# The prologue of a feed-forward tile, issued inside the up-projection loop of the tile before

### What does this kernel compute?

```python
x = x + o @ w_out                       # o: attention output, 4096 x 1024
h = rms_norm(x, ffn_norm)
u = causal_depthwise_conv(h @ w_up, conv_w, conv_b)   # width 3 over the sequence
gate, val = u[..., :D_FF], u[..., D_FF:]
x = x + (jax.nn.silu(gate) * val) @ w_down
...
return rms_norm(x, final_norm)          # after layer 1 only
```

### What was edited?

The prologue is cut in two functions. `prologue_a` (output projection, residual add, statistics) of tile ti+1 is issued in tile ti at step 4 of the 11 steps of the up-projection loop, `prologue_b` (scaling, transposes) at step 8. The loads of the next tile are issued at step 1 instead of step 2. `p4hT` and the statistics have two buffers; the halo is copied straight from the other `p4hT`. The store and the loads of weights keep their places in the program.

```diff
-            for ti, (t0, T) in enumerate(tiles):
-                nsub = T // 128
-                xb = ti % 2
-                sub0 = t0 // 128
-                if ti == 0:
-                    load_tile(0)
-                for s in range(nsub):
+            def prologue_a(tj):
+                t0_, T_ = tiles[tj]
+                ns_ = T_ // 128
+                xb_ = tj % 2
+                for s in range(ns_):
                     for hf in range(2):
                         for k in range(NK):
                             sc.op("pe", lambda e, s=s, hf=hf, k=k: e.matmul(
                                 psY[hf][:, :], lhsT=oT[:, k, s * 128:(s + 1) * 128], rhs=wo[:, k, hf * 512:(hf + 1) * 512],
                                 start=(k == 0), stop=(k == NK - 1)), reads=[R_oTt, R_wres], writes=[R_Y[hf]])
...
+                rms_rstd(xb_, ns_, 1e-6, 1)
+
+            def prologue_b(tj):
...
+                for s in range(ns_):
                     hbi = s % 2
+                    sc.op("dve", lambda e, s=s, hbi=hbi, xb_=xb_: e.tensor_scalar(
+                        out=hb[hbi][:, :], in0=xin[xb_][:, s, :], scalar1=stats[1][2][:, s:s + 1], scalar2=None, op0=ALU.mult),
+                        reads=[R_x[xb_], R_stat[1]], writes=[R_hb[hbi]])
                     for k in range(NK):
                         sc.op("pe", lambda e, hbi=hbi, k=k: e.transpose(out=psT[:, k, :], in_=hb[hbi][:, k * 128:(k + 1) * 128],
                                                                         identity=self.ident[:, :]),
                               reads=[R_hb[hbi], self.R_const], writes=[R_T])
+                    sc.op("act", lambda e, s=s, hi_=hi_: e.activation(out=hT2[hi_][:, :, 2 + s * 128:2 + (s + 1) * 128], in_=psT[:, :, :], func=AF.Copy),
+                          reads=[R_T], writes=[R_hT2[hi_]])
+
+            load_tile(0)
+            prologue_a(0)
+            prologue_b(0)
+            for ti, (t0, T) in enumerate(tiles):
...
                 for gi in range(NFF // 2):
                     wi = wctr[0] % NWS
                     wctr[0] += 1
                     sc.dma("sp", wup[wi][:, :, :, :, :], self.wup_s[l][:, 2 * gi:2 * gi + 2, :, :, :], sc.dsem("p4wu%d" % wi),
                            reads=self.R_wup[l], writes=[R_wu[wi]])
-                    if gi == 2 and ti + 1 < len(tiles):
+                    if gi == 1 and ti + 1 < len(tiles):
                         load_tile(ti + 1)
+                    if gi == 4 and ti + 1 < len(tiles):
+                        prologue_a(ti + 1)
+                    if gi == 8 and ti + 1 < len(tiles):
+                        prologue_b(ti + 1)
```

More of the change, by code:

```diff
@@ L973, in phase_ffn @@
             R_hb = [sc.res() for _ in range(2)]
[L974 to L977, removed]
+            hT2 = [self.sb(st, "p4hT%d" % i, [128, NK, TM + 2], BF16) for i in range(2)]
+            R_hT2 = [sc.res() for _ in range(2)]
             g = self.sb(st, "p4g", [128, NFF, TM], BF16)
@@ L981, in phase_ffn @@
             R_junk = sc.res()
[L982 to L985, removed]
+            stats = [[self.sb(st, "p4st%d_%d" % (a, b), [128, 4], F32) for b in range(3)] for a in range(2)]
+            R_stat = [sc.res() for _ in range(2)]
             t1 = [[self.sb(st, "p4t1_%d%d" % (a, b), [128, TM], F32) for b in range(2)] for a in range(2)]
@@ L1002, in phase_ffn @@
             R_T = sc.pres()
-            sc.op("dve", lambda e: e.memset(halo[:, :, :], 0.0), writes=[R_halo])
             cwl = lambda j_, ch: self.cw[:, (l * 3 + j_) * 44 + ch:(l * 3 + j_) * 44 + ch + 1]
@@ L1007, in phase_ffn, with rms_rstd @@
             uctr = [0]
-            def rms_rstd(xb, nsub, eps):
+            def rms_rstd(xb, nsub, eps, si_):
+                ssq, rt, rstd = stats[si_]
                 for s in range(nsub):
[L1011 to L1016, removed]
+                    sc.op("act", lambda e, s=s, ssq=ssq: e.activation(out=junk[:, :], in_=xin[xb][:, s, :], func=AF.Square,
+                                                                      accum_out=ssq[:, s:s + 1]),
+                          reads=[R_x[xb]], writes=[R_junk, R_stat[si_]])
+                sc.op("act", lambda e, ssq=ssq, rt=rt: e.activation(out=rt[:, 0:nsub], in_=ssq[:, 0:nsub], func=AF.Sqrt, scale=1.0 / D, bias=eps),
+                      reads=[R_stat[si_]], writes=[R_stat[si_]])
+                sc.op("dve", lambda e, rt=rt, rstd=rstd: e.reciprocal(out=rstd[:, 0:nsub], in_=rt[:, 0:nsub]), reads=[R_stat[si_]], writes=[R_stat[si_]])
             def load_tile(tj):
@@ L1037, in phase_ffn @@
                                 start=(k == 0), stop=(k == NK - 1)), reads=[R_oTt, R_wres], writes=[R_Y[hf]])
[L1038 to L1043, removed]
+                        sc.op("dve", lambda e, s=s, hf=hf, xb_=xb_: e.tensor_tensor(
+                            out=xin[xb_][:, s, hf * 512:(hf + 1) * 512], in0=psY[hf][:, :], in1=xin[xb_][:, s, hf * 512:(hf + 1) * 512], op=ALU.add),
+                            reads=[R_Y[hf], R_x[xb_]], writes=[R_x[xb_]])
+                rms_rstd(xb_, ns_, 1e-6, 1)
+            def prologue_b(tj):
+                t0_, T_ = tiles[tj]
+                ns_ = T_ // 128
+                xb_ = tj % 2
+                hi_ = tj % 2
+                if tj == 0:
+                    sc.op("dve", lambda e: e.memset(hT2[0][:, :, 0:2], 0.0), writes=[R_hT2[0]])
+                else:
+                    Tp = tiles[tj - 1][1]
+                    sc.op("act", lambda e, hi_=hi_, Tp=Tp: e.activation(out=hT2[hi_][:, :, 0:2], in_=hT2[1 - hi_][:, :, Tp:Tp + 2], func=AF.Copy),
+                          reads=[R_hT2[1 - hi_]], writes=[R_hT2[hi_]])
+                for s in range(ns_):
                     hbi = s % 2
-                    sc.op("dve", lambda e, s=s, hbi=hbi, xb=xb: e.tensor_scalar(
-                        out=hb[hbi][:, :], in0=xin[xb][:, s, :], scalar1=rstd[:, s:s + 1], scalar2=None, op0=ALU.mult),
-                        reads=[R_x[xb], R_stat], writes=[R_hb[hbi]])
+                    sc.op("dve", lambda e, s=s, hbi=hbi, xb_=xb_: e.tensor_scalar(
+                        out=hb[hbi][:, :], in0=xin[xb_][:, s, :], scalar1=stats[1][2][:, s:s + 1], scalar2=None, op0=ALU.mult),
+                        reads=[R_x[xb_], R_stat[1]], writes=[R_hb[hbi]])
                     for k in range(NK):
@@ L1051, in phase_ffn @@
                               reads=[R_hb[hbi], self.R_const], writes=[R_T])
-                    sc.op("act", lambda e, s=s: e.activation(out=hT2[:, :, 2 + s * 128:2 + (s + 1) * 128], in_=psT[:, :, :], func=AF.Copy),
-                          reads=[R_T], writes=[R_hT2])
-                sc.op("act", lambda e, T=T: e.activation(out=halo[:, :, :], in_=hT2[:, :, T:T + 2], func=AF.Copy), reads=[R_hT2], writes=[R_halo])
+                    sc.op("act", lambda e, s=s, hi_=hi_: e.activation(out=hT2[hi_][:, :, 2 + s * 128:2 + (s + 1) * 128], in_=psT[:, :, :], func=AF.Copy),
[4 more added lines that the diff above has]
+            for ti, (t0, T) in enumerate(tiles):
+                nsub = T // 128
+                xb = ti % 2
+                sub0 = t0 // 128
+                hti = ti % 2
                 for gi in range(NFF // 2):
@@ L1067, in phase_ffn @@
                             for k in range(NK):
-                                sc.op("pe", lambda e, ui=ui, gv=gv, k=k, wi=wi, jj=jj, T=T: e.matmul(
-                                    psU[ui][gv][:, 0:T + 2], lhsT=wup[wi][:, jj, gv, k, :], rhs=hT2[:, k, 0:T + 2],
-                                    start=(k == 0), stop=(k == NK - 1)), reads=[R_wu[wi], R_hT2], writes=[R_U[ui][gv]])
+                                sc.op("pe", lambda e, ui=ui, gv=gv, k=k, wi=wi, jj=jj, T=T, hti=hti: e.matmul(
+                                    psU[ui][gv][:, 0:T + 2], lhsT=wup[wi][:, jj, gv, k, :], rhs=hT2[hti][:, k, 0:T + 2],
+                                    start=(k == 0), stop=(k == NK - 1)), reads=[R_wu[wi], R_hT2[hti]], writes=[R_U[ui][gv]])
                         for gv in range(2):
@@ L1097, in phase_ffn @@
                 if last:
-                    rms_rstd(xb, nsub, 1e-6)
+                    rms_rstd(xb, nsub, 1e-6, 0)
                     for s in range(nsub):
                         sc.op("dve", lambda e, s=s, xb=xb: e.scalar_tensor_tensor(
-                            out=xin[xb][:, s, :], in0=xin[xb][:, s, :], scalar=rstd[:, s:s + 1], in1=gfin[:, :], op0=ALU.mult, op1=ALU.mult),
-                            reads=[R_x[xb], R_stat, R_gf], writes=[R_x[xb]])
+                            out=xin[xb][:, s, :], in0=xin[xb][:, s, :], scalar=stats[0][2][:, s:s + 1], in1=gfin[:, :], op0=ALU.mult, op1=ALU.mult),
+                            reads=[R_x[xb], R_stat[0], R_gf], writes=[R_x[xb]])
                 sc.dma("sp", xdst[t0:t0 + T, :].rearrange("(s p) d -> p s d", p=128), xin[xb][:, 0:nsub, :], sc.dsem("p4st%d" % xb),
```

### What did one profiled run look like?

The page is one execution under the profiler, slowest core; times in us unless marked ns, Lnnn a source line. Parts: engine busy times, 40 slices in busy tenths (PEclk is TensorE's granted clock), DMA queues, the critical chain, the costliest instruction groups (busy, mean ns, idle before and its releaser), DMA issues.

```text
span 8261.7 us, 121844 instructions; the slowest of 8 cores (8213.9 to 8261.7 us)
## 1 busy us (share of the span) xinstructions
PE 5727.4 (69%) x34880; PEld 2976.6 (36%) x34880; DVE 3421.4 (41%) x6756; ACT 4071.4 (49%) x7962; POOL 959.1 (12%) x1100
## 2 busy tenths in 40 slices
PE   1567678876665598889477466566665664888888
PEld 1344322222222244444344333333333342444444
DVE  1455435556666355555355311111111113456455
ACT  3112168865555244334422277677776772334334
POOL 2333233200000122111000000000000001112111
PEclk9878989987888799999699787777777776899898
DMA  5445545300000434333422200000000003333333
GB/s 176 136 133 162 184 137 149 114 26 26 26 6 12 134 128 151 142 131 124 153 58 65 58 6 17 21 21 19 4 21 21 6 1 125 125 113 139 130 117 120
DMA packets 334191, 710.18 MB, mean 86 GB/s; under 512 B 134000, under 2 KB 222192, under 8 KB 291312
## 3 DMA queue, kind: packets, MB, share of 16 engines
q1 hardware_dynamic: 290416, 548.22, 20.2%
q0 software_dynamic: 43136, 154.17, 6.0%
HBM read 540.77 MB, written 162.59 MB: 85 GB/s over the span
## 4 chain that ended last, share of the span: by engine, by line
PE 55%; ACT 16%; DVE 12%; issue 9%; DMA 6%; DVEq 1%; ACTq 1%; POOL 1%; SPq 0%; POOLq 0%
PE t_p4U L1068 16%; PE t_p3S L913 8%; PE t_p4Y L1091 7%; ACT t_p3pt L918 7%; PE t_p3O L840 7%; PE t_p2ps L569 4%; DVE t_p3rec L850 3%; PE t_p3O L822 3%; PE t_p2psV L676 3%; PE t_p4Y L1035 3%; DMA t_stf<-w_in 2%; ACT t_p2qb L572 2%; DMA t_p4wdn<-wdn_s 1%; ACT t_p4junk L1011 1%; PE t_p2psG L601 1%
## 5 line engine op out<-in xcount | busy, mean ns | idle before, releaser
L918 ACT ACTIVATE t_p3pt<-t_p3S 128x512 bf16<-128x512 f32 (+1 forms) x4416 | 2191.7, 556 | 700.2 <-PE t_p3S L913 496.9
L1068 PE MATMUL t_p4U<-t_p4hT,t_p4wu 128*128 128x386 bf16 (+1 forms) x7744 | 1290.6, 328 | 34.9 <-ACT t_p4hT L1052 29.4
L1086 POOL TENSOR_TENSOR t_p4g<-t_p4sg,t_p4t 128x384 bf16<-128x384 f32 (+1 forms) x484 | 471.6, 974 | 6150.6 <-ACT t_p4sg L1084 4180.3
L822 PE MATMUL t_p3O<-t_p3pt,t_p3v 128*128 128x512 bf16 (+3 forms) x2112 | 832.2, 394 | 405.0 <-DVE t_p3pt L925 313.7
L913 PE MATMUL t_p3S<-t_p3qa,t_p3ka 128*128 128x512 bf16 (+1 forms) x2208 | 981.8, 450 | 115.5 <-DMA t_p3v<-v_s 115.4
L840 PE MATMUL t_p3O<-t_p3v,t_p3pt 128*128 128x129 bf16 x8448 | 943.5, 236 | 145.7 <-ACT t_p3pt L918 86.8
L1068 PEld LDWEIGHTS t_p4U<-t_p4hT,t_p4wu 128*128 128x128 bf16 x7744 | 759.3, 99 | 563.6 <-issue 95.0
L929 DVE TENSOR_TENSOR t_p3pt<-t_p3pt,t_p3tri 128x128 bf16<-128x128 bf16 x768 | 178.9, 238 | 1734.5 <-ACT t_p3pt L918 1732.6
L840 PEld LDWEIGHTS t_p3O<-t_p3v,t_p3pt 128*128 128x128 bf16 x8448 | 622.5, 105 | 662.3 <-issue 632.6
L1077 DVE SCALAR_TENSOR_TENSOR t_p4t<-t_p4U,t_cw,t_p4t 128x384 f32<-128x384 f32 (+1 forms) x968 | 581.7, 601 | 242.3 <-ACT t_p4t L1074 132.6
L913 PE MATMUL t_p3S<-t_p3qa,t_p3kb 128*128 128x512 bf16 x1632 | 662.9, 409 | 0.0
(11 more groups left out here) (101 smaller groups left out, 5529.6 us busy)
## 6 DMA issues: line engine op xcount, KB each, us to landing
t_p4wu<-wup_s SPq DMA_DIRECT2D x242, 1024.0 KB, 5.7
t_stf<-w_up POOLq DMA_DIRECT2D x64, 512.0 KB, 4.6
t_stf<-w_in POOLq DMA_DIRECT2D x48, 512.0 KB, 4.8
t_stf<-w_dn POOLq DMA_DIRECT2D x44, 512.0 KB, 4.5
t_p1x<-x SPq DMA_DIRECT2D x8, 2048.0 KB, 12.0
wup_s<-t_stb POOLq DMA_DIRECT2D x64, 256.0 KB, 3.0
v_s<-t_p2v SPq DMA_DIRECT2D x32, 512.0 KB, 3.7
t_p3v<-v_s SPq DMA_DIRECT2D x32, 512.0 KB, 4.3
```

Of the source, the lines that this page charges most:

```text
L822: sc.op("pe", lambda e, bank=bank, kt=kt, h=mp["h"], pi=pi, lo=lo, hi=hi, stt=stt, last=last: e.matmul(psO[bank][:, lo:hi], lhsT=v4[:, kt, ...
L918: sc.op("act", lambda e, si=si, pi=pi, lo=lo, hi=hi: e.activation(out=pt[pi][:, lo:hi], in_=psS[si][:, lo:hi], func=AF.Exp, scale=0.125), ...
L1068: sc.op("pe", lambda e, ui=ui, gv=gv, k=k, wi=wi, jj=jj, T=T: e.matmul(psU[ui][gv][:, 0:T + 2], lhsT=wup[wi][:, jj, gv, k, :], rhs=hT2[:, ...
L1086: sc.op("pool", lambda e, ui=ui, j=j, T=T, sgi=sgi: e.tensor_tensor(out=g[:, j, 0:T], in0=sg[sgi][:, 0:T], in1=t1[ui][1][:, 0:T], op=ALU.m ...
```

### How long did it take before?

| | |
|---|---|
| time, median of 2 runs | 8689.84 us (8601.43 and 8778.26) |
| profiled execution, its own time | 8262.89 us |
| its span on the slowest core | 8261.7 us |
| TensorE matmul, busy | 5727.4 us (69%) |
| ScalarE, busy | 4071.4 us (49%) |
| VectorE, busy | 3421.4 us (41%) |
| chain that ended last: TensorE, ScalarE, VectorE | 55%, 16%, 12% |
| down-projection, one stretch of it (7511 to 7540 us) | TensorE busy 28.84 of 29 us, DMA 1 GB/s, granted clock 1.00 |
| prologue in layer 1 (7417 to 7451 us) | TensorE busy 16.60 of 34 us, granted clock 0.70 |
| up-projection (7452 to 7511 us) | TensorE 59.00, VectorE 49.12, ScalarE 35.82 of 59 us, granted clock 0.98 |
| one square with its accumulation (ScalarE, 128x1024) | 1.06 us and 0.19 us |
| one load of an activation table | 1.28 us |
| one scaling into bf16 (VectorE) | 0.76 us |
| one eviction of a transposed tile (ScalarE) | 1.02 us |
| conv step on VectorE, 128x384 | 0.62 us, four per pair of channels |

### What happened to the run time?

The kernel now needs 3.2% more time.

| | before | after |
|---|---|---|
| median of all timed executions | 8434.98 us (10 runs) | 8757.67 us (11 runs) |
| ratio after to before | | 1.0322, 95% interval 1.0292 to 1.0352 |
| between two stores, layer 0 (core 0, median of the first nine) | 113.4 us | 126.4 us |
| between two stores, layer 1 (same) | 122.8 us | 136.5 us |

The change made the kernel slower by 3.2%, about 265 us on 8260 us.

What follows compares the result with a forecast made beforehand. Where the change acts, TensorE was taken to set the pace, idle only in the prologue. A net +8 us at each of 20 boundaries gave +160 us on 8690; it predicted 8840 us, range 8700 to 8970.

Steps and rivals of the forecast that it cites:

- 8 us per boundary: Tile boundaries of both layers: net loss of 8 us at each of 20 boundaries, +160 us on 8690.
- its likeliest case, within 2%: Whole kernel: time within 2% of before, chance 0.54; slower by over 2% had 0.40, faster by over 2% 0.06.
- The wait for weights: Up-projection start after the down-projection: new gap of 9 us in layer 0, 19 in layer 1, each plus a restart.
- Landing behind the store: First megabyte of up-weights behind the 1.5 MB store: lands between 5.0 and 11.3 us later, taken as 8.
- What the move wins in mid-loop: Prologue moved into the up-projection loop: 3 to 4 us won in layer 0, about 3 in layer 1's same part.
- Slow restarts: TensorE after every longer gap: 2.6 us lost, 32 matmuls in 9.8 us instead of 7.2; half a restart in mid-loop.
- A boundary of layer 1: Prologue cost before the change: about 23 us in layer 1, including 7.9 us of final norm and a slow restart.
- weights landing in 5 us and no dearer restarts: The forecast's other way, at the boundaries: each nearly balances, giving 8715 us, not slower; no separate chance given.
- The rival: Moved prologue in mid-loop: its waits and clock cause the loss, ratio above 1.02 even without weight waits; no chance given.

### Why the kernel became slower, and the forecast fell short

**Main cause.** The weights of the next tile's up-projection leave only after the store of the tile, which waits for the last residual add and in layer 1 for the final norm. In the kernel before, the serial prologue stood between that moment and the first use of the weights. With the prologue moved away, TensorE needs them directly after the down-projection: it stands idle for 11.7 us per boundary in layer 0 and 21.4 in layer 1. With the first three weight loads issued ahead of the down-projection, and nothing else altered, a tile took 115.2 us instead of 126.4 in layer 0 and 123.1 instead of 136.5 in layer 1, against 113.4 and 122.8 before the change: over nine tenths of the loss per tile was gone. The same edit on the kernel before changed nothing (113.4 and 122.8).

**What the forecast had right.** It forecast this wait, at 9 and 19 us. It forecast that ScalarE and VectorE, working in order, would take back most of what the move wins: 3 us were forecast behind the out-projection and 3.04 measured. It forecast a rise in both layers by about the same amount. And 8757.67 us lies within its range of 8700 to 8970, but that is luck in good part. The forecast started from 8690 us, the median of two executions, and ten of the kernel before have 8435; the measured 3.2% on 8690 would give 8970, the upper edge. The too high start and the too small rise offset each other.

**Where it was too low.** It counted 8 us per boundary, 160 us or 1.8%; 13.0 and 13.7 us were measured, 3.2%, so that its likeliest case, within 2%, was not what came. In layer 0, where its terms add up to 7.6 us, three of them were mis-sized:

- The wait for weights: 9 us forecast, 11.7 measured. Landing behind the store had been put at 8 us, between the 5.0 of a load and the 11.3 of store and load one after the other; it took 10.2. With the loads ahead of the store but still held until the last add, weights were usable after 5.2 us and the gap was 6.6: the store's 1.5 MB cost about 5 us.
- What the move wins in mid-loop: 3 to 4 us forecast, 2.6 of them in waits (11.2 down to 8.6); the waits fell by 1.8 us. The serial prologue had left 14.5 us between out-projection and up-projection, 3.0 of them transposes; the moved one leaves 3.0 and 9.7. Around the transposes 5.6 us of waits had been expected and 6.6 came.
- Slow restarts: one and a half were counted after the move in layer 0, in place of one, 1.3 us more. In the tile read here the granted clock was 0.50 after each of the three gaps, also after the one of 3.0 us, and its 352 up-projection matmuls took 63.2 us instead of 59.9 (59.5 to 61.1 in the tiles of the kernel before), 3.3 us more.

Against the forecast these are 2.7, 0.8 and 2.0 us too little. Together 11.7 - 1.8 + 3.3 is 13.2 us, beside 13.0 measured. In layer 1 the new gap of 21.4 us stands for one of 7.9 ahead of the out-projection, which is 13.5 more; the restarts add about 4 us to the up-projection and the continuous out-projection gives back 2.3 (13.4 us before, 11.1 after), and the mid-loop waits fell by 0.3. That is 14.9, beside 13.7 measured; the rest of 1.2 us is not assigned, and the gaps and the busy times of different tiles are mixed here.

Two sums of the forecast don't close, though its total doesn't use them. A boundary of layer 1 was put at 23 us, and its terms (14, 7.9 and another restart of 2.6) give 24.5. And with weights landing in 5 us and no dearer restarts, its terms leave about 2.4 us per boundary in layer 0 and 5.1 in layer 1, so 8765 us and not 8715.

**The rival** was that the interleaving itself, its waits and its clock, makes the kernel slower. It isn't the cause, since with early weights only 1.8 and 0.3 us per tile remain. But it is why the change would have won nothing even with its weights in time. With the scalings placed at least one step ahead of the transposes and the transposes of one block per step, on top of the early weights, a tile took 108.9 and 118.1 us on core 0, below the 113.4 and 122.8 of the kernel before: the waits around the transposes arose because these stood directly behind work of the other engines issued at the same place. The 3.0 us behind the out-projection stayed.

**What stays open.** With early weights a new wait came after the first three steps, 1.1 to 2.4 us in layer 0 and up to 4.3 in layer 1. The trace ties it to the fourth weight load, which the queue held back behind the load of the next x, and that one waited 5.3 us per boundary for the store to land; no run moves this load. The change itself had moved it one step forward, and what this costs alone was not tried. Per tile and on cores 0 to 3 the repaired kernels did better than in the metric: the shortest time of the slowest core was 8335.69 us with early weights and 8287.94 with the prologue spread out as well, beside 8253.72 for the kernel before. So no version of the move was shown to be faster than the kernel before on the slowest core.

### What carries over to other kernels?

Before a stage is moved off the critical path, ask what else it covered: list the transfers that are issued after the previous stage and used after this one, and move their issue with it, ahead of any store that waits for compute. And cut a prologue that goes into another loop so that each engine's part is issued a step ahead of its user: dropped in as one block, this one brought its chain of waits along (9.7 us for 3.0 us of transposes).

### What was not expected of the hardware?

A gap of 3.04 us was enough, in most tiles though not in all, for TensorE to restart at a granted clock of 0.50, as after a gap of 11.7 us; with three such restarts in a tile the up-projection took 63.2 us instead of 59.9 with one. And 1 MB of weights issued right behind a 1.5 MB store became usable after 10.2 us, nearly the sum of what each took at the head of the queue (6.2 and 5.2), although the two go in opposite directions.
